# Routing of a mixture of experts in a streaming encoder step: early choice, summed places, wide row masks

**Profile.** How to read it: one execution, slowest core, us unless ns; L and a number is a source line. 1 busy time by engine, 2 the same in 40 slices (tenths; PEclk the granted TensorE clock), 3 DMA queues, 4 the chain that set the end, 5 groups by cost and what they waited for, 6 DMA issues and landing times. The chain is left out here.

```text
span 1277.1 us, 22183 instructions
## 1 busy us (share of the span) xinstructions
PE 1122.8 (88%) x8219; PEld 785.1 (61%) x8220; DVE 547.1 (43%) x1081; ACT 473.4 (37%) x913; POOL 271.4 (21%) x392
## 2 busy tenths in 40 slices
PE   4999999999968999999789789983499999799926
PEld 4999999999935666666466578863133333233302
DVE  4442104302355777777445354437223233223217
ACT  4421121222125666766544323210343444334412
POOL 1102122220021244577100021110112222122103
PEclk9999999999958999999888899995599999899978
DMA  5302222220050000000374542108588899999547
GB/s 190 122 30 72 76 77 91 78 92 31 1 198 2 10 18 10 9 10 10 122 282 150 178 135 97 46 33 336 195 308 328 314 379 416 404 399 393 220 166 283
DMA packets 72994, 201.52 MB, mean 158 GB/s; under 512 B 11033, under 2 KB 31769, under 8 KB 64720
## 3 DMA queue, kind: packets, MB, share of 16 engines
q1 hardware_dynamic: 61056, 169.64, 36.4%
q0 software_dynamic: 11856, 30.75, 6.4%
HBM read 176.11 MB, written 32.37 MB: 163 GB/s over the span
## 5 line engine op out<-in xcount | busy, mean ns | idle before, releaser
L564 PE MATMUL psP<-w_hi,xn_hi 128*128 128x256 f32 (+1 forms) x864 | 248.4, 288 | 3.4 <-DVE xn_lo L448 2.0
L564 PE MATMUL psP<-w_lo,xn_hi 128*128 128x256 f32 (+1 forms) x864 | 243.1, 281 | 0.0
L564 PE MATMUL psP<-w_hi,xn_lo 128*128 128x256 f32 (+1 forms) x864 | 242.3, 280 | 0.0
L2194 PE MATMUL psG<-w_gu,xgT 128*64 x384 | 180.4, 614 | 12.2 <-DVE xgT L2303 9.7
L2196 PE MATMUL psG<-gu_right,xgT 128*64 128x512 f32 x384 | 180.4, 614 | 0.0
L564 PEld LDWEIGHTS psP<-w_hi,xn_hi 128*128 128x128 f32 (+1 forms) x864 | 156.8, 181 | 4.5 <-DVE xn_lo L448 2.4
L564 PEld LDWEIGHTS psP<-w_lo,xn_hi 128*128 128x128 f32 (+1 forms) x864 | 156.9, 182 | 0.0
L564 PEld LDWEIGHTS psP<-w_hi,xn_lo 128*128 128x128 f32 (+1 forms) x864 | 156.8, 181 | 0.0
L359 ACT ACTIVATE nat<-psP 128x256 f32<-128x256 f32 (+1 forms) x104 | 39.9, 383 | 231.3 <-PE psP L564 231.3
L2194 PEld LDWEIGHTS psG<-w_gu,xgT 128*64 128x64 f32 x384 | 51.6, 140 | 117.2 <-issue 117.2
L2245 ACT ACTIVATE gu_right<-w_gu 128x1024 f32 x100 | 102.2, 1050 | 51.0 <-DMA w_gu<-in_w_up 25.4
(11 more groups left out here) (314 smaller groups left out, 1977.4 us busy)
## 6 DMA issues: line engine op xcount, KB each, us to landing
w_gu<-in_w_gate SPq DMA_DIRECT2D x32, 1024.0 KB, 8.1
w_gu<-in_w_up SPq DMA_DIRECT2D x32, 1024.0 KB, 8.7
w_dn<-in_w_down SPq DMA_DIRECT2D x32, 1024.0 KB, 8.7
w<-in_w_in SPq DMA_DIRECT2D x18, 512.0 KB, 3.6
y<-expert_rows SPq DMA_DIRECT2D x16, 512.0 KB, 10.4
Kc<-in_cache_sb_k SPq DMA_DIRECT2D x4, 1024.0 KB, 6.7
Vc<-in_cache_sb_v SPq DMA_DIRECT2D x8, 512.0 KB, 8.1
Kc<-in_cache_diff_k SPq DMA_DIRECT2D x4, 1024.0 KB, 10.6
```

The costliest lines, as they stand in the source:

```text
L564: last = nc.tensor.matmul(psP[0:m, u % NPS, 0:BW], x[:, c, tok], y[b % 2][:, c, :], start=first, stop=final)
L2194: nc.tensor.matmul(psG[0:HALF_T, :].rearrange("p (o g f) -> p o g f", o=1, g=2), xgT[:, c, 0:HALF_T], gu5[:, ds(left % RING, 1), :, c, :], ...
```

**Timings so far.**

| | before |
|---|---|
| time, median of 3 runs (lowest to highest) | 1274.34 us (1273.33 to 1278.5) |
| profiled execution: time, span | 1279.0 us, 1277.1 us |
| TensorE, VectorE, ScalarE, GpSimd busy over the span | 88%, 43%, 37%, 21% |
| 866 to 898 us (routing): TensorE, VectorE busy | 10.18, 27.90 of 32 us |
| same stretch: DMA share, bytes moved | 0.95, 379 GB/s |
| 898 to 930 us: TensorE busy, DMA share | 16.34 of 32 us, 0.51 |
| 1000 to 1100 us (experts): TensorE busy, DMA share | 96.05 of 100 us, 0.97 |

**Reference program.**

```python
def hier_moe(xn, w_group, b_group, w_router, b_router, w_gate, w_up, w_down):
    xf = xn.reshape(-1, D_MODEL)                                  # 1072 x 1024
    g_logits = xf @ w_group + b_group                             # 4 groups
    g_prob = softmax(g_logits); g_idx = argmax(g_logits)
    g_w = take(g_prob, g_idx)
    e_logits = (xf @ w_router + b_router).reshape(T, 4, 8)[g_idx] # 8 experts of the group
    top_p, top_i = top_k(softmax(e_logits), 2)
    top_p = top_p / sum(top_p)
    expert_id = g_idx * 8 + top_i                                 # 32 experts
    gates = sum(one_hot(expert_id, 32) * (g_w * top_p))
    for e in range(32):                                           # D_EXPERT = 256
        acc += (silu(xf @ w_gate[e]) * (xf @ w_up[e])) @ w_down[e] * gates[:, e]
```

**Patch.** Seven tiles are chosen in `mix_out` by a new function `decide`, after the logits of the seventh; `route` chooses the last two. The places are summed in one accumulator of TensorE: for each tile, products with a matrix of ones add its counts to all later tiles and to a block of totals, and products with a strictly triangular matrix add the rank within the tile, all in bf16. The row masks are six to an instruction, in bf16, and the token's number is carried on the other side of the product, split in a part below 129 and a multiple of 16. The table of half tiles comes from a comparison over 128 partitions, a sum, and a product that turns it into a row. The gates are computed after the tables. Only two experts' weights are loaded in `route`; those of experts 2 to 4 are loaded at the start of `experts`.

```diff
+DECIDED = 7
+EARLY = 2
@@ mix_out, VectorE @@
+        nc.vector.memset(g["gpad"][:, :, :], -3e38).then_inc(dve_own, 1)
...
             if t >= 1:
                 keep_logits(t - 1)
+            if t == DECIDED:
+                dve.wait_ge(r_kept, DECIDED)
+                then(decide(nc.vector, then, g, pr, 0, DECIDED))
...
+def decide(V, then, g, pr, a, b):
+    n = b - a
+    some = slice(a, b)
+    EL = g["logits"][:, :, NG:].rearrange("p t (g e) -> p t e g", g=NG)
+    then(V.tensor_copy(g["gpad"][:, some, 0:NG], g["logits"][:, some, 0:NG]))
+    for t in range(a, b):
+        last = V.max(g["gm"][:, t, :], g["gpad"][:, t, :])
+    then(last)
+    for t in range(a, b):
+        last = V.max_index(g["gi"][:, t, :], g["gm"][:, t, :], g["gpad"][:, t, :])
+    then(last)
+    then(V.tensor_copy(g["gf"][:, some], g["gi"][:, some, 0]))
+    then(V.tensor_tensor(g["oh"][:, some, :], bc(g["gf"][:, some], [P, n, NG], 2),
+                         bc(g["iota"][:, 0:NG], [P, n, NG], 1), ALU.is_equal))
+    for t in range(a, b):
+        last = V.tensor_tensor(pr[:, t - a, :, :], EL[:, t, :, :], bc(g["oh"][:, t, :], [P, EPG, NG], 1), ALU.mult)
+    then(last)
+    then(V.reduce_sum(g["sel"][:, some, :], pr[:, 0:n, :, :], AX_X))
...
+    for x in range(2):
+        last = V.tensor_tensor(g["M"][:, x, some, :], bc(g["ef"][:, some, x], [P, n, NE], 2),
+                               bc(g["iota"][:, 0:NE], [P, n, NE], 1), ALU.is_equal)
+    return last
@@ route, GpSimd @@
+        pool.wait_ge(for_act, TILES)
+        nc.gpsimd.tensor_tensor(value[:, :, 1, :], in_tile[:, :, :],
+                                g["base16"].unsqueeze(2).to_broadcast([P, 2 * NT, MAPT]),
+                                ALU.mult).then_inc(pool_done, 1)
         pool.wait_ge(map_ready, 1)
         gather_tile(pool, nc, g, 0)
@@ route, DMA queue @@
-        for e in range(RING):
+        for e in range(EARLY):
             load_gate_up(sp, nc, A, g, e)
             load_down(sp, nc, A, g, e)
@@ route, VectorE @@
+        decide(V, then, g, pr, DECIDED, NT).then_inc(late_decided, 1)
...
+        dve.wait_ge(sums_full, COUNTS)
+        then(V.tensor_scalar(cnt_i[:, :], psA[:, TOTALS:TOTALS + NE], 1.0, float(HALF_T - 1), ALU.max, ALU.add))
+        then(V.tensor_scalar(cnt_i[:, :], cnt_i[:, :], 6, None, ALU.logical_shift_right))
+        then(V.tensor_copy(nt[:, 1:], cnt_i[:, :]))
+        then(V.tensor_tensor_scan(incl[:, :], nt[:, :], nt[:, :], 0.0, ALU.add, ALU.max))
+        then(V.scalar_tensor_tensor(pos[:, :, :], bc(incl[:, 0:NE], [P, NT, NE], 1), float(HALF_T),
+                                    psA[:, 0:TOTALS].rearrange("p (t e) -> p t e", e=NE), ALU.mult, ALU.add))
+        for n in range(2):
+            last = V.tensor_tensor(chosen[:, n], g["M"][:, n], pos[:, :, :], ALU.mult)
...
+        for n in range(0, 2 * NT, BATCH):
+            V.tensor_tensor(in_row[:, n:n + BATCH, :], bc(row_f[:, n:n + BATCH], [P, BATCH, P], 2),
+                            bc(g["iota"], [P, BATCH, P], 1), ALU.is_equal).then_inc(one_hot_and_te, 1)
+        then(V.tensor_scalar(below[:, :], incl[:, 1:], g["row1"], None, ALU.is_lt))
+        V.reduce_sum(te[:, :], below[:, :], AX_X).then_inc(one_hot_and_te, 1)
...
+        dve.wait_ge(te_full, 1)
+        V.tensor_scalar(g["half_expert"][:, :], psE[0:1, 0:HALVES], float(NE - 1), None, ALU.min)
+        dve.wait_ge(sums_full, MAP)
+        then(V.tensor_copy(pair[:, :], psMap[:, 0:MAPT]))
+        then(V.scalar_tensor_tensor(pair[:, :], psMap[:, MAPT:2 * MAPT], 16.0, pair[:, :], ALU.mult, ALU.add))
...
         V.tensor_tensor(g["slot_token"][:, :], number[:, :], empty[:, :], ALU.add).then_inc(map_ready, 1)
+        dve.wait_ge(act_done, EXPONENTS)
...
@@ route, TensorE @@
+        def count(t):
+            r = rows_in(t)
+            ahead = NT - t
+            for x in range(2):
+                last = nc.tensor.matmul(psA[:, NE * (t + 1):TOTALS + NE].rearrange("p (t e) -> p t e", e=NE), ones[r, :],
+                                        M[r, x, t, :].unsqueeze(1).to_broadcast([rows_of(t), ahead, NE]),
+                                        start=(t == 0 and x == 0), stop=False)
+            for x in range(2):
+                last = nc.tensor.matmul(psA[:, NE * t:NE * t + NE], before[r, :], M[r, x, t, :], start=False,
+                                        stop=(t == FULL and x == 1))
+            return last
...
         for n in range(2 * NT):
+            if n % BATCH == 0:
+                pe.wait_ge(one_hot_and_te, n // BATCH + 1)
+            r = rows_in(n % NT)
+            last = nc.tensor.matmul(psMap[:, 0:2 * MAPT], in_row[r, n, :],
+                                    value[r, n, :, :].rearrange("p v m -> p (v m)"),
+                                    start=(n == 0), stop=(n == 2 * NT - 1))
+        last.then_inc(sums_full, 1)
+        pe.wait_ge(one_hot_and_te, TE)
+        nc.tensor.matmul(psE[0:1, 0:HALVES], te[0:HALVES, 0:1], g["ident"][0:HALVES, 0:HALVES],
+                         start=True, stop=True).then_inc(te_full, 1)
@@ experts, DMA queue @@
+        for e in range(EARLY, RING):
+            load_gate_up(sp, nc, A, g, e)
+            load_down(sp, nc, A, g, e)
         for e in range(RING, NE):
```

More of the change, by code:

```diff
@@ L91, in shape_constants @@
     c["sin"] = np.concatenate([np.sin(ang)] * 2, 2).reshape(P, -1).astype(np.float32)
[L92 to L97, removed]
+    c["row1"] = (q + 1).astype(np.float32)
+    base = P * np.arange(NT)[None, :] + NTOK * np.arange(2)[:, None]
+    c["base16"] = np.broadcast_to((base.reshape(1, -1) // 16).astype(np.float32), (P, 2 * NT)).copy()
     c["iota"] = np.broadcast_to(np.arange(P, dtype=np.float32), (P, P)).copy()
@@ L166, in build @@
         g["logits"] = sb(keep, "logits", [P, NT, NG + NE])
+        g["gpad"] = sb(keep, "gpad", [P, NT, 8])
+        g["gm"] = sb(keep, "gm", [P, NT, 8])
+        g["gi"] = sb(keep, "gi", [P, NT, 8], U32)
+        g["gf"] = sb(keep, "gf", [P, NT])
+        g["oh"] = sb(keep, "oh", [P, NT, NG])
+        g["sel"] = sb(keep, "sel", [P, NT, EPG])
+        g["em"] = sb(keep, "em", [P, NT, 8])
+        g["ei"] = sb(keep, "ei", [P, NT, 8], U32)
+        g["ef"] = sb(keep, "ef", [P, NT, 2])
+        g["M"] = sb(keep, "M", [P, 2, NT, NE], BF16)
         with ExitStack() as st:
@@ L1497, in mix_out @@
     xT = sb(st, "xT", [P, KC, P])
+    pr = sb(st, "pr_early", [P, DECIDED, EPG, NG])
     junk = sb(st, "junk2", [P, D], BF16)
@@ L1751, in keep_logits @@
                                     ALU.add).then_inc(r_kept, 1)
+        nc.vector.memset(g["gpad"][:, :, :], -3e38).then_inc(dve_own, 1)
+        own[0] += 1
         then(nc.vector.memset(g["logits"][:, :, :], 0.0))
@@ L1848, in _, with bc @@
             router(t - 1)
+def decide(V, then, g, pr, a, b):
+    def bc(ap, shape, axis):
+        return ap.unsqueeze(axis).to_broadcast(shape)
+    n = b - a
[15 more added lines that the diff above has]
+    then(V.reduce_sum(g["sel"][:, some, :], pr[:, 0:n, :, :], AX_X))
+    for t in range(a, b):
+        last = V.max(g["em"][:, t, :], g["sel"][:, t, :])
+    then(last)
+    for t in range(a, b):
+        last = V.max_index(g["ei"][:, t, :], g["em"][:, t, :], g["sel"][:, t, :])
+    then(last)
+    then(V.tensor_copy(g["ef"][:, some, :], g["ei"][:, some, 0:2]))
+    for x in range(2):
+        last = V.scalar_tensor_tensor(g["ef"][:, some, x], g["gf"][:, some], float(EPG), g["ef"][:, some, x],
+                                      ALU.mult, ALU.add)
+    then(last)
+    for x in range(2):
+        last = V.tensor_tensor(g["M"][:, x, some, :], bc(g["ef"][:, some, x], [P, n, NE], 2),
+                               bc(g["iota"][:, 0:NE], [P, n, NE], 1), ALU.is_equal)
+    return last
 def gather_tile(pool, nc, g, t):
@@ L1862, in route @@
 def route(nc, A, g, st, sb, sem):
[L1866 to L1869, removed]
+    LATE = NT - DECIDED
+    HALVES = 2 * MAPT
+    BATCH = 6
+    TOTALS = NT * NE
+    pr = sb(st, "pr_late", [P, LATE, EPG, NG])
     ge = sb(st, "ge", [P, NT, NG])
     gw = sb(st, "gw", [P, NT])
[L1872 to L1877, removed]
-    dd = sb(st, "dd", [P, NT])
-    M = sb(st, "M", [P, 2, NT, NE])
-    Ms = sb(st, "Ms", [P, NT, NE])
-    pos = sb(st, "pos", [P, NT, NE])
[L1882 to L1889, removed]
+    dd = sb(st, "dd", [P, NT])
+    inv = sb(st, "inv", [P, NT])
+    before = sb(st, "before_b", [P, P], BF16)
+    ones = sb(st, "ones_b", [P, P], BF16)
+    cnt_i = sb(st, "cnt_i", [P, NE], I32)
+    nt = sb(st, "nt", [P, 1 + NE])
+    incl = sb(st, "incl", [P, 1 + NE])
+    pos = sb(st, "pos", [P, NT, NE])
+    chosen = sb(st, "chosen", [P, 2, NT, NE])
     place = sb(st, "place", [P, 2, NT])
@@ L1894, in route @@
     tile_f = sb(st, "tile_f", [P, 2 * NT])
-    HOT = 4
-    in_row = sb(st, "in_row", [P, HOT, P])
+    in_row = sb(st, "in_row", [P, 2 * NT, P], BF16)
     in_tile = sb(st, "in_tile", [P, 2 * NT, MAPT])
-    cmp = sb(st, "cmp", [1, 2 * MAPT, NE])
-    te = sb(st, "te", [1, 2 * MAPT])
```

(111 more changed lines are left out.)

**Estimate beforehand.** Routing was taken as bound by VectorE's chain up to the slot table: 16 to 17 us off it, about 2 from an earlier gather, up to 1 lost to early choosing; in sum 17 us, giving 1257 us, range 1252 to 1264.

**Outcome.** New time over old: 0.9834, so faster.

| | before | after |
|---|---|---|
| time, median (lowest to highest) | 1273.84 us (1271.27 to 1278.5), 4 runs | 1254.57 us (1250.16 to 1259.3), 4 runs |
| ratio of after to before, 95% interval | | 0.9834 (0.98 to 0.9868) |
| span of the profiled execution | 1277.1 us | 1248.4 us |
| routing begins, first product of an expert begins | 867.05, 913.43 us | 858.03, 884.02 us |
| last tile's rows copied out (DVE y) | 1221.48 us | 1192.60 us |

The change makes the kernel faster by 1.7%, about 21 us (17 to 25 by the interval). The profiled spans differ by 28.7 us, because 9.0 us of that arose ahead of the output projection, in stages with the same code.

A forecast was written before the change was run, and what follows sets the result against it.

The forecast's parts named there:

- Step 1: Routing chain on VectorE: four pieces shrink, saving about 7, 3, 2.5 and 4 us, 16 to 17 us in all.
- step 3: Behind the slot table: with two experts loaded instead of five, first gather lands and is transposed in about 7, saving 2 us.
- Step 2: Output projection: choosing seven tiles early costs VectorE some 7 us, fitting idle stretches or costing up to 1 us.
- Step 4: Experts' stage: experts 2 to 4 load after routing with some 15 us to spare; later tiles shift whole.
- the loss that the forecast feared: Experts' stage: held-back loads starve first tiles, losing the 17 us and about 8 more, 1282 us; slower given 0.03.

**Why the prediction was right, and which step was mis-sized.**

Forecast was a gain of 17 us, to 1257 us; the kernel went from 1273.84 to 1254.57 us, a ratio of 0.9834 (0.98 to 0.9868).

**The main cause.** Routing ended when the later of two things was done. One is the gather of the first tile's rows, which GpSimd issues right behind VectorE's slot table, and which had to land. The other is the DMA queue's engine, which had to issue its last weight load, the load of each matrix waiting until the same matrix of the expert before had landed. In the four traces that record when the gather landed, the next stage opens 0.3 to 0.4 us after the later of the two. These are the rows of the kernel before; the last is GpSimd's first instruction of the next stage:

```profile
900.82 0.38 SPq L1476 DMA_DIRECT2D w_dn<-in_w_down  x1
901.09 1.13 POOL L1856 DMA_INDIRECT xg<-normed_scratch,token_idx  x1 [0.97 <-POOL token_idx L1853]
...
908.99 0.18 POOL L2124 COPY token_idx<-slot_token 128x1 int32<-128x1 int32 x1 [6.77 <-POOLq L180]
```

The gather came last: it was issued behind 32.53 us of chain and landed 7.6 us after its issue, at 908.7 us. The queue's engine was done at 901.20 us, its last load issued 34.0 us after its first. So a shorter chain alone could gain only some 7 us, an estimate from these rows, before the loads held the stage instead. The change shortened both: the chain to 15.54 us, the loads to two experts, the last issued 11 us into the stage. With fewer loads on the queue the gather also landed 4.2 us after its issue, as it did with two loads and the old routing. The first product of an expert so comes 26.0 us after routing begins instead of 46.4, and those 20.4 us pass to the end almost whole: 19.7 us from routing to the end of the span.

**Neither half does it alone.** With the new routing but all five experts loaded in it, the kernel took 1267.15 us (ratio to before 0.9958, 0.9919 to 0.9997). The table was ready after the same 15.54 us and then waited 20.3 us for the transposes, and the first product came 6.1 us sooner than before instead of 20.4. With the old routing and only two experts loaded in it, it took 1275.84 us (0.9999, 0.9972 to 1.0026), no measurable gain; in its trace the first product comes 3.3 us sooner.

**Step 1, the chain on VectorE gets 16 to 17 us shorter: right, each piece within 1 us.** It lost 17.0 us. Choosing and counting, forecast at 7 saved, saved 6.9 (11.74 to 4.84 us); from the counts to the first mask 3.2 (forecast 3; 7.81 to 4.61); the masks 3.3 (2.5; 6.97 to 3.71); from the last mask to the table 3.6 (4; 6.0 to 2.4). It helped that VectorE worked almost without a pause on this chain: the longest idle time in it was 0.63 us, ahead of the counts. That these 17 us also come off the span hung on the loads, which is step 3.

**Step 2, choosing seven tiles early fits into idle time of the output projection: right.** Seven tiles took 6.6 us, and the residual of the last tile came 13.80 us after the one before it, as before (13.81), with 0.49 us left to spare. With all nine chosen and counted in routing, the first product came 7.3 us later after routing began; in the times the loss is 3.4 us by the ratios and 4.3 by the medians, within their spread.

**Step 3, loading two experts in routing instead of five is worth 2 us, as the first gather lands sooner: the step that failed.** The gather effect is there, 3.4 us instead of 2: with two experts loaded, transposes begin 6.0 us behind the table instead of 9.4, and with the old routing kept 6.1. But the step took the loads for traffic beside the stage, and did not see that issuing them is itself work that the stage must finish. Undoing this part alone delays the first product by 14.3 us of the 20.4, and costs 13 to 16 us in the times. That the sum came out is in this respect luck: the change held both parts. Had it held only the shorter chain, the same sum would have promised about 15 us where the medians show 8.5 (1275.64 to 1267.15) and the ratio 5.4.

**Step 4, the loads held back do not starve the loop, and the later tiles shift whole: right.** From the first product to the last tile's copy it was 308.1 us before and 308.6 after. The third expert's first load is issued 21.5 us after routing begins instead of 13.7, yet the copy of the first tile's rows comes 25.3 us after the first product, 25.7 before. So the loss that the forecast feared, from a weight stream that never catches up, did not occur.

**What to carry to other kernels.**

Where stages end at a common point, list for each engine when it leaves the stage, the DMA queues' engines too. A queue whose loads wait for one another can hold the stage as a chain of compute does, and the wait that the profile names is only the one that came last. What shortening that one is worth ends where the next one stands: here 17 us off the chain were worth 6 us to the first product while the loads stayed. So shorten both, or move what one of them issues across the border. On a chain on one engine almost without pauses, the sum of the durations removed came out here within a microsecond.

**What was not expected of the hardware.**

The three wide masks, alike in size, took 0.96, 1.97 and 0.95 us. The instructions of the mask line in the changed kernel (duration ns min/median/max), and GpSimd's product beside them:

```profile
L2027 DVE TENSOR_TENSOR in_row<-row_f,const x3: 945/959/1965, 867.5 to 870.2; 128x768 bf16<-128x768 f32 x3
```
```profile
867.51 1.99 POOL L1974 TENSOR_TENSOR value<-in_tile,const 128x612 bf16<-128x612 f32 x1 [8.56 <-DVE in_tile L2022]
```

The first mask began 0.03 us before GpSimd's product; the second is the slow one and finishes 0.8 us after that product's end at 869.50. The longest was again 1965 and 1966 ns in two other kernels with this pair. The Trainium skill, "SBUF — State Buffer", section "SBUF: two separate sides", says that VectorE and GpSimd share a port pair as an exclusive lock, taken also by a VectorE operation with two SBUF inputs when GpSimd reads SBUF, and that the loser waits for the whole instruction. The trace agrees in that the mask begun while the product ran, at 868.36 us, took 1.0 us longer than the other two; no run took the product away from GpSimd to isolate it.
